# Split-weight buffers at other start addresses modulo 64 bytes

## The edit

The one allocation for the four buffers of split weights grows by 32 words, and the two tensors WH and WL over it become one, under_r, in which the four buffers start at words 0, 2052, 4114 and 6166. Before, they started at words 0 and 2048 (WH) and 4096 and 6144 (WL). Relative to the old places modulo 64 bytes the buffers are thus 0 and 16 (high) and 8 and 24 (low) bytes on, which puts them at 32, 48, 40 and 56 modulo 64. Everything allocated behind moves up by 128 bytes (MH to 120416, for instance). Which piece uses which buffer, and all instructions, waits and orders, are as before; TensorE's, VectorE's and ScalarE's rows carry the name under_r where they had WH and WL.

```diff
-        under = sb("under", [P, 2 * SPLITS * SLOT])
-        under_base = nc.lookup_mloc(under).addr
-        WH = nc.alloc_sbuf_tensor_at("WH", [P, SPLITS, SLOT], F32R, offset=under_base)
-        WL = nc.alloc_sbuf_tensor_at("WL", [P, SPLITS, SLOT], F32R, offset=under_base + 4 * SPLITS * SLOT)
+        under = sb("under", [P, 2 * SPLITS * SLOT + 32])
+        under_r = nc.alloc_sbuf_tensor_at("under_r", [P, 2 * SPLITS * SLOT + 32], F32R, offset=nc.lookup_mloc(under).addr)
+        WH_AT = (0, SLOT + 4)
+        WL_AT = (2 * SLOT + 16 + 2, 3 * SLOT + 16 + 6)
...
-        def split_slot(key, part):
+        def split_slot(key, starts):
             kt, width = piece_shape(key)
-            return part[:, split_at[key] % SPLITS, 0:kt * width]
+            start = starts[split_at[key] % SPLITS]
+            return under_r[:, start:start + kt * width]
...
-            nc.scalar.copy(split_slot(key, WH), raw_slot(key)).then_inc(act_done, mark("act", ("rounded", k)))
+            nc.scalar.copy(split_slot(key, WH_AT), raw_slot(key)).then_inc(act_done, mark("act", ("rounded", k)))
...
-            nc.vector.tensor_tensor(split_slot(key, WL), raw_slot(key), split_slot(key, WH).bitcast(F32),
+            nc.vector.tensor_tensor(split_slot(key, WL_AT), raw_slot(key), split_slot(key, WH_AT).bitcast(F32),
                                     ALU.subtract).then_inc(dve_done, mark("dve", ("split", k), used(key)))
...
-            return tuple(split_slot(key, part).rearrange("p (t n) -> p t n", n=n) for part in (WH, WL))
+            return tuple(split_slot(key, part).rearrange("p (t n) -> p t n", n=n) for part in (WH_AT, WL_AT))
```

## The program it belongs to

```python
def first_block(x, c, ctx, ...):
    for i in range(2):
        h = modulate(x, norm_mix[i], sh1, sc1)          # scales from c @ w_ada[i]
        o, oc = gla_mixer(...) if i == 0 else mla_mixer(...)
        x = x + g1 * o
        x = x + g2 * conv_ffn(modulate(x, ...), ffn_w_up[i], ..., ffn_w_down[i])
        ...

def second_block(x, mem, ...):
    for l in range(2):
        xn = rmsnorm_2(x, norm_mix[l])
        qa, ka, va, qb, ..., qi, ki, wi, gates = split(xn @ w_in[l])
        y = sum of three gated attentions, each @ its w_up[l]
        x = x + y @ w_out[l]
        x = x + memory_cross_attention(...)
        x = x + (silu(h @ w_g) * (h @ w_u)) @ w_down[l]   # width 2816
    return rmsnorm_2(x, final_norm)
```

## Baseline

| | |
|---|---|
| runs, median (lowest to highest) | 3987.62 us (3985.57 to 3990.09), 3 runs |
| profiled execution, span from first to last instruction | 3977.9 us |
| TensorE busy, matmuls | 3783.3 us, 95%, 19602 |
| VectorE, ScalarE busy | 2043.0 us (51%), 1435.2 us (36%) |
| mean granted TensorE clock | 0.986 |

### One profiled run, no edit

One profiled execution on the slowest core, in us unless ns is written; L12 is line 12 of the kernel. 1 busy time (PEld: TensorE's weight loads), 2 busy tenths in 40 slices (PEclk: granted clock), 3 DMA queues, 4 the chain that ended last, 5 costly groups with the idle time before them and its releaser, 6 DMA issues.

```text
span 3977.9 us, 48452 instructions
## 1 busy us (share of the span) xinstructions
PE 3783.3 (95%) x19602; PEld 2955.7 (74%) x19602; DVE 2043.0 (51%) x3194; ACT 1435.2 (36%) x2364; POOL 58.0 (1%) x115
## 2 busy tenths in 40 slices
PE   7999999999989898999999999899998999999998
PEld 5677878888865556887777678688877776876887
DVE  4553454545543326556786634544368765354444
ACT  4322332222244423333244443422233445443222
POOL 0000000000000000000010000000000000000000
PEclk9999999999999999999999999999999999999999
DMA  6321433333210012332322133233342222322331
GB/s 203 106 75 48 142 106 97 106 122 111 70 39 25 24 43 85 96 96 88 108 88 73 50 96 101 59 106 95 93 118 65 87 64 75 106 74 85 96 96 64
DMA packets 400235, 346.14 MB, mean 87 GB/s; under 512 B 11984, under 2 KB 367824, under 8 KB 399888
## 3 DMA queue, kind: packets, MB, share of 16 engines
q1 hardware_dynamic: 393056, 321.71, 26.7%
q0 software_dynamic: 6960, 21.34, 1.9%
HBM read 330.96 MB, written 2.10 MB: 84 GB/s over the span
## 4 chain that ended last, share of the span: by engine, by line
PE 79%; DVE 8%; ACT 4%; issue 2%; ACTq 0%; DVEq 0%
PE ps L453 53%; PE ps L464 4%; PE ps L466 4%; PE ps L465 3%; DVE WL L415 2%; PE ps L2373 1%; PE ps L2351 1%; ACT WH L407 1%; PE ps L1960 1%; PE ps L1973 1%; PE ps L690 1%; PE ps L691 1%; PE ps L692 1%; PE ps L621 1%; PE ps L3059 1%
## 5 line engine op out<-in xcount | busy, mean ns | idle before, releaser
L415 DVE TENSOR_TENSOR WL<-ring,WH 128x2048 fp32r<-128x2048 f32 (+4 forms) x245 | 498.3, 2034 | 378.5 <-ACT WH L407 378.1
L407 ACT CAST WH<-ring 128x2048 fp32r<-128x2048 f32 (+4 forms) x245 | 415.8, 1697 | 391.9 <-PE ps L453 314.9
L453 PE MATMUL ps<-MH,WH 128*128 128x512 f32 (+1 forms) x1024 | 400.1, 391 | 8.1 <-DVE WL L415 8.1
L453 PE MATMUL ps<-ML,WH 128*128 128x512 f32 (+1 forms) x1024 | 399.8, 390 | 0.0
L453 PE MATMUL ps<-MH,WL 128*128 128x512 f32 (+1 forms) x1024 | 399.8, 390 | 0.0
L453 PE MATMUL ps<-IH,WH 128*128 128x512 f32 (+1 forms) x880 | 327.6, 372 | 7.0 <-DVE WL L415 3.1
L453 PE MATMUL ps<-IL,WH 128*128 128x512 f32 (+1 forms) x880 | 324.9, 369 | 0.0
L453 PE MATMUL ps<-IH,WL 128*128 128x512 f32 (+1 forms) x880 | 324.2, 368 | 0.0
L464 PE MATMUL ps<-MH,WH 128*128 128x512 f32 x768 | 321.8, 419 | 0.0
L466 PE MATMUL ps<-MH,WL 128*128 128x512 f32 x768 | 301.6, 393 | 0.0
L465 PE MATMUL ps<-ML,WH 128*128 128x512 f32 x768 | 300.7, 391 | 0.0
(11 more groups left out here) (340 smaller groups left out, 7027.8 us busy)
## 6 DMA issues: line engine op xcount, KB each, us to landing
ring<-in_w_in SPq DMA_DIRECT2D x62, 1024.0 KB, 5.2
ring<-in_w_ada SPq DMA_DIRECT2D x48, 1024.0 KB, 8.0
ring<-in_ffn_w_up SPq DMA_DIRECT2D x88, 512.0 KB, 5.2
ring<-in_w_gu SPq DMA_DIRECT2D x88, 512.0 KB, 5.1
ring<-in_ffn_w_down SPq DMA_DIRECT2D x28, 768.0 KB, 4.5
ring<-in_w_down SPq DMA_DIRECT2D x28, 768.0 KB, 4.4
ring<-in_gla_w_in SPq DMA_DIRECT2D x24, 512.0 KB, 4.4
arena_m<-arena_m POOLq DMA_DIRECT2D x72, 128.0 KB, 2.9
```

The lines of the kernel that those rows point to most:

```text
L407: nc.scalar.copy(split_slot(key, WH), raw_slot(key)).then_inc(act_done, mark("act", ("rounded", k)))
L415: nc.vector.tensor_tensor(split_slot(key, WL), raw_slot(key), split_slot(key, WH).bitcast(F32), ALU.subtract).then_inc(dve_done, mark("dve ...
L453: m = nc.tensor.matmul(out, l, r, start=(i == 0), stop=(i == len(pairs) - 1))
```

## On the chip

Run time went up by 1.1%.

The changed kernel takes 4031.44 us, the median of 4 runs (4020.01 to 4034.29), beside 3988.86 us (3985.57 to 3990.62) for the kernel before: a ratio of 1.0106, with a 95% interval of 1.0092 to 1.012. It is slower by 42.6 us where the prediction said 33. The profiled execution spans 4029.9 us, 52.0 more than the one of before. A few of these microseconds may be the clock: in the last measurement of the kernel before, its run at a mean granted clock of 0.986 takes 3981.94 us and those at 0.983 take 3990.25 to 3990.86, while the changed kernel takes 4020.01 in its one run at 0.986 and 4031.16 to 4034.29 in the three at 0.982. At 0.986, one run each, the difference is 38 us.

What follows compares the result with a forecast made beforehand. TensorE, back to back, was taken as the bound, through the time between matmul starts. +38 us (512 columns) less 4 (256 columns) gave +34, then +33 for waits; 3987.6 + 33 is about 4021 us, range 3962 to 4052.

Steps and rivals of the forecast that it cites:

- The bound and the place: TensorE, busy 95% of the span; 512-column intervals in feed-forward stretches were to go from 226.67 to 230 to 233 ns.
- the split on both engines: VectorE and ScalarE split rows L415 and L407 were to stay at 2290 and 1903 ns, nothing charged.
- the 68-column piece: Last columns of w_in's index part, slices stepping by 272 bytes, 231.25 ns each; it was to stay as it is.
- The address as cause: Claim that the load's address, or its address relative to the moving operand modulo 64, slows 512-column matmuls by 4.6 to 6.67 ns.
- The two witnesses: First block's output projection from the ring (233.33 ns) and the 68-column piece (231.25 ns), against 226.67 aligned.
- The sum's largest term: 512 columns, weight stationary: 3.0 to 5.1 ns new on 9,700 matmuls, 29 to 49 us, taken as 38.
- 256 columns: Stationary-weight matmuls were to gain 2.4 ns for 1,650, 4 us less; the 1,152 with moving weights nothing.
- The attention stages: A tenth of the matmuls sits there beside waits, so the sum of +34 us was lowered to +33.
- Nothing changes: Rival: the rhythm also locks at a constant offset of 8, 16 or 24; 3980 to 3996 us, chance 0.15.
- Faster: Rival: the 13.3 ns is a clash of two reads that 8-byte offsets avoid; 3960 us, or 3840; chance 0.27.
- Slower by more: Rival: loads at 8 modulo 16 take two accesses, bounding WL at 256 columns; 55 us on top, 4075; chance 0.06.
- The weighed rule: Skill's two-port rule: loading next weights takes no read bandwidth, so address would not matter and time stay 3988; prediction disagreed.

Runs made afterwards that it cites:

- pad_only: Against the kernel before, the allocation grows by 32 words with all four buffers at their old places, so only what lies behind moves 128 bytes: 4035.87 us, 1.0124.
- all_at_0: Against the kernel before, 32 unused bytes ahead of the split weights put weights and all behind at 0 modulo 64 and 256, distances kept: 3987.64 us, 1.0002.
- odd_pieces_16: Against the kernel before, second high and low buffers 16 bytes on, low parts a further 256, allocation 512 larger; distances 0 (even pieces), 240 (odd): 1.0015.
- all_four_8: Against the kernel before, the larger allocation (128 bytes more) with all four split-weight buffers 8 bytes on: 1.0131.
- all_four_16: Against the kernel before, the larger allocation (128 bytes more) with all four split-weight buffers 16 bytes on: 1.0125.
- both_128: Against the kernel before, 128 unused bytes ahead of the split weights, so weights and activations both move and their distance stays: 1.0005.
- weights_64: Against the kernel before, all four buffers 64 bytes on and the allocation 256 larger; distance 192, or 64 short of a multiple: 4034.21 us, 1.0125.

## Afterwards

### Why the prediction was right, and where it was not

The forecast was slower, about 4021 us; measured were 4031.44. The direction and the place of the loss were forecast rightly, the rule behind them was not.

**The bound and the place** held: TensorE is back to back, the time follows the interval of the 512-column matmuls, and that rose from 226.67 to 232.30 ns, inside the 230 to 233 named. All rows that were to stay stayed: the split on both engines, the 68-column piece.

**The address as cause** held, the form of it fell. "Everything behind them moves by 128 bytes, which leaves them at 32 modulo 64" was costed at nothing, and it is by itself the whole loss (pad_only, 1.0124). The two witnesses were read as residues modulo 64, since 226.67 had only been seen where both operands were 32 modulo 64. But both operands were then also equal modulo 256, and the rows of before can't tell one from the other: the ring, at 0 modulo 64, is also 96 from its moving operand modulo 256, and the 68-column slices step by 272 bytes, 16 modulo 256. I took the smaller modulus without a reason. By it pad_only would have cost nothing and all_at_0 would have mended the ring; neither came true. That the forecast came out on the right side owes something to chance: its 8 and 24 bytes of the low parts are really 72 and 88, and the high parts' 16 bytes, which it charged in full, cost 0.15% with the same shift of the low parts (odd_pieces_16). The two halves don't add: 1.0124 and 1.0138 alone, 1.0106 together. Why together is a little less isn't shown; the intervals (232.4, 233.9, 232.30) order them the same way.

**The sum's largest term** was undersized: 38 us for some 4 ns times 9,700, with the loss that is already paid put at 1.6 ns from durations. By starts it is 14.19 ns less 13.33, 0.9; the new mean is 19.01, and the term is 4.82 times 9,700, 47 us. That is inside the 29 to 49 given for it.

**256 columns**: the sign held, the size did not. The stationary ones gained 0.9 ns each, not 2.4, 1.5 us in place of 4. The moving ones gained 0.5 ns, 0.5 us; nothing was allowed.

**The attention stages** were to keep little of the loss, as a tenth of the matmuls sits beside waits. They kept very little, for another reason. The window of the first in the kernel before, then in the changed kernel (length, then busy time of PE, PEld, DVE, ACT and POOL, granted clock, DMA share, GB/s):

```profile
1896.32:2300.00 403.68, 385.30 (x2247) 287.87 (x2246) 279.96 (x569) 171.32 (x386) 22.20 (x45) 0.99 0.25 76
```
```profile
1920.34:2324.80 404.46, 386.66 (x2247) 288.26 (x2246) 279.66 (x569) 171.32 (x386) 22.10 (x45) 0.99 0.25 76
```

0.8 us more for 404 us. TensorE is idle 18.4 us before and 17.8 after (length less busy), so waits take up next to nothing. These stages had not settled before: the mean rest at 512 columns is 16.7 ns there and 19.0 after, 2.3 more instead of 5.6 in the feed-forward stretch (13.3 to 19.0).

**The rivals.** Nothing changes: refuted by 232.30 ns, although its mechanism exists, as an offset of 16 that is constant within a piece settles (odd_pieces_16). Faster: no kernel has a run of 48 matmuls at 512 columns that averages under 226.6 ns, but at 256 columns the rest does fall to 7.1 ns with moving weights 64 short of a multiple, so the idea that it is in part a clash of two reads was not empty. Slower by more, from loads at 8 modulo 16: all_four_8 and all_four_16 are 1.0131 and 1.0125, with intervals that overlap, and the 256-column rest of all_four_8 is 11.27 ns, under the 12.89 of before, so no bill of 55 us exists.

**The weighed rule.** Moving only one operand costs 1.24% (pad_only), moving both alike costs nothing (both_128). The Trainium skill, "TensorE: Matmul & The Clock Gate", section "Step-by-step: what each phase is for", has the load of the next weights take no bandwidth from the running matmul; by that rule neither would cost anything, and the runs do not agree with it for this pair of reads. Whether bandwidth is what is lost they don't show.

**What stays open.** That the distance decides is shown; what in the chip makes it so is not. Why 112 settles in one stretch and not in the next, and why 64 past costs 2.2 ns and 64 short 6.7, wasn't resolved; what 32 would do wasn't tried; nor were the low parts moved alone, by 72 and 88 bytes, with all high parts at 0.

### What to carry to other kernels

When TensorE is back to back, compare the interval between starts (not the duration) across buffers of the same shape; where it differs at the same clock, work out the distance of moving and stationary operand modulo 256, and keep it at a multiple: in this kernel, whose time is set by matmuls of 512 columns, giving it up cost 0.15 to 1.4%. A change of an allocation's size is a change of every distance across it, so padding is done in multiples of 256, or on both sides. And before a pattern of addresses is named by a modulus, ask which larger modulus the same rows would fit as well: one kernel that moves only by the smaller one settles it.

### What the runs showed of the hardware

For a matmul of 128 x 128 by 512 columns with its own weight load, the mean interval in a long stretch takes one of a few values and holds it: 226.67, 228.9, 232.3 to 232.4, 233.33 or about 233.9 ns, at a clock of 1.00 throughout. Averages over 96 matmuls differ by at most 0.3 ns within a stretch. Single intervals are even only in some of these states: 226 or 227 ns at 226.67, and 233 or 234 in all_four_8; in weights_64 they lie between 230 and 236, and in the changed kernel most lie between 228 and 235. The same code at the same distance can hold 226.67 in one stretch and 233.33 in a later one (all_four_16).

With 256 columns the order is another: 120.0 ns at a multiple of 256 (last pair), and 106.7 + 7.1 = 113.8 on the mean with moving weights 64 bytes short of a multiple. What is best for one width is not for the other.
